# A hybrid decoder layer on eight cores: the last two plain chunks become a seventh pair of seven products

**Profiler page.** One profiled execution on the slowest core, in us unless ns is written; L12 is line 12 of the kernel. 1 busy time (PEld: TensorE's weight loads), 2 busy tenths in 40 slices (PEclk: granted clock), 3 DMA queues, 4 the chain that ended last, 5 costly groups with the idle time before them and its releaser, 6 DMA issues.

```text
span 286.2 us, 4801 instructions; the slowest of 8 cores (285.3 to 286.2 us)
## 1 busy us (share of the span) xinstructions
PE 276.4 (97%) x1379; PEld 227.7 (80%) x1379; DVE 192.8 (67%) x383; ACT 144.9 (51%) x308; POOL 14.1 (5%) x25
## 2 busy tenths in 40 slices
PE   7899999999999999999999999999999999999991
PEld 7689778888888888877887887788788788789881
DVE  2676775879989688759469368648846935529553
ACT  4776399948454535446268058238416614422030
POOL 0000200000000100001001002000100000001100
PEclk9999999999999999999999999999999999999999
DMA  6999999982987542233333422511205033733303
GB/s 127 318 311 326 334 283 320 267 261 78 230 254 256 157 130 82 91 130 110 112 73 112 111 73 66 157 37 39 74 0 147 3 96 124 176 119 113 110 23 124
DMA packets 16120, 42.62 MB, mean 149 GB/s; under 512 B 2016, under 2 KB 2144, under 8 KB 16096
## 3 DMA queue, kind: packets, MB, share of 16 engines
q1 hardware_dynamic: 15952, 42.32, 49.7%
q10 hardware_dynamic: 144, 0.00, 0.0%
HBM read 41.27 MB, written 1.05 MB: 148 GB/s over the span
## 4 chain that ended last, share of the span: by engine, by line
PE 83%; DMA 8%; DVE 2%; issue 2%; ACT 2%; SPq 1%; DVEq 0%; POOLq 0%; ACTq 0%
PE proj L797 38%; PE proj L668 26%; PE proj L891 8%; DMA biased<-w_blocks 5%; PE ps_state L736 4%; DMA stage<-first 3%; PE ps_pair L813 1%; PE proj L836 1%; PE ps_turn L721 1%; PE ps_turn L824 1%; SPq L509 1%; PE ps_pair L871 1%; PE ps_pair L868 1%; PE ps_pair L857 0%; ACT x_sb L1081 0%
## 5 line engine op out<-in xcount | busy, mean ns | idle before, releaser
L797 PE MATMUL proj<-w_sb,x_sb 128*128 128x512 f32 x504 | 120.0, 394 | 1.0 <-ACT tok L1100 0.7
L797 PEld LDWEIGHTS proj<-w_sb,x_sb 128*128 128x128 f32 x504 | 93.0, 188 | 22.3 <-issue 3.6
L668 PE MATMUL proj<-w_sb,x_sb 128*128 128x512 f32 x336 | 79.6, 393 | 0.3 <-DVE w_sb L1284 0.2
L668 PEld LDWEIGHTS proj<-w_sb,x_sb 128*128 128x128 f32 x336 | 62.1, 188 | 13.6 <-issue 0.9
L1081 ACT CAST x_sb<-stage 128x512 fp32r<-128x512 f32 x30 | 18.1, 622 | 34.2 <-DVE stage L1391 33.3
L1420 DVE TENSOR_TENSOR x_sb<-stage,x_sb 128x512 fp32r<-128x512 f32 x30 | 20.2, 689 | 18.2 <-ACT x_sb L1081 18.1
L647 POOL TENSOR_TENSOR rs<-zs,minus_half 128x1 f32<-128x1 f32 x16 | 10.6, 672 | 189.3 <-DVE zs L1355 189.3
L1391 DVE TENSOR_TENSOR stage<-stage,proj 128x512 f32<-128x512 f32 x12 | 8.2, 682 | 12.4 <-PE proj L761 12.4
L998 ACT ACTIVATE stage<-stage 128x1024 f32<-128x1024 f32 x13 | 13.8, 1058 | 5.3 <-DMA stage<-x_rows 5.3
L1284 DVE SCALAR_TENSOR_TENSOR w_sb<-stage,gain,w_sb 128x512 fp32r<-128x512 f32 x18 | 12.4, 747 | 3.0 <-ACT w_sb L1007 2.9
L736 PEld LDWEIGHTS ps_state<-kv_sb 128*128 128x128 f32 x112 | 13.7, 191 | 0.6
(11 more groups left out here) (191 smaller groups left out, 347.5 us busy)
## 6 DMA issues: line engine op xcount, KB each, us to landing
stage<-x_rows SPq DMA_DIRECT2D x16, 512.0 KB, 5.3
stage<-x_turned SPq DMA_DIRECT2D x24, 256.0 KB, 3.1
stage<-w_blocks SPq DMA_DIRECT2D x9, 512.0 KB, 8.1
kv_sb<-w_blocks SPq DMA_DIRECT2D x5, 512.0 KB, 6.8
stage<-w_out_att SPq DMA_DIRECT2D x4, 512.0 KB, 4.5
stage<-w_out_ret SPq DMA_DIRECT2D x4, 512.0 KB, 4.6
stage<-first SPq DMA_DIRECT2D x6, 256.0 KB, 7.7
biased<-w_pairs SPq DMA_DIRECT2D x3, 512.0 KB, 6.7
```

Source lines behind the costliest of these rows:

```text
L668: mm = nc.tensor.matmul(bank[:, 0:width], rows(xp, k), w_part(b, wp, k), start=(first and k == ks[0] and xp + wp == 0), stop=(last and k = ...
L797: mm = nc.tensor.matmul(bank[:, :], left(g, xp)[:, k, :], w_sb[:, RIGHT_SLOT[p], wp, k, :], start=(p in ("P1", "P5", "P2") and k == 0 and ...
```

**Old kernel.**

| | before |
|---|---|
| median of 3 runs | 287.52 us (287.06 to 287.82) |
| profiled execution, its own time | 288.01 us |
| span of its slowest core | 286.2 us (eight cores: 285.3 to 286.2) |
| PE busy (matmul) | 276.4 us, 97% of the span |
| DVE busy (VectorE) | 192.8 us, 67% |
| ACT busy (ScalarE) | 144.9 us, 51% |
| granted TensorE clock, mean of each core | 0.993 to 0.998 |
| chain that ended last | PE 83%, DMA 8%, DVE 2%, issue 2%, ACT 2% |
| moved by DMA | 42.62 MB, mean 149 GB/s |

**Reference program.**

```python
def retention(q, k, v):            # chunks of 128 rows, 4 heads of 128
    scores = einsum('bnihd,bnjhd->bnhij', qc, kc) * intra_decay
    inner = einsum('bnhij,bnjhe->bnihe', scores, vc)
    kv = einsum('bnjhd,hj,bnjhe->bnhde', kc, zeta, vc)   # k^T v of every chunk
    state = chunk_decay * state + kv_c                   # scan: all chunks before
    o = inner + einsum('bnihd,hi,bnhde->bnihe', qc, xi, prev)
    return group_norm(o)

def reference(x, g_pre, w_in, sinks, w_out, g_post):     # x 2048 x 1024
    h = rms_norm(x, g_pre)
    rq, rk, rv, rg, aq, ak, av, ag = split(h @ w_in)     # rq, rk, rv: 512 columns each
    ret = retention(rq, rk, rv) * silu(rg)
    att = swa_sink_attention(aq, ak, av, sinks) * silu(ag)
    return x + rms_norm(concat([ret, att]) @ w_out, g_post)
```

**Change tried.** The two plain chunks and all that served them (`plain`, `plain_state`, `keep_v`, `keep_k`, `x_high`, `x_low`, `h_high`, `h_low`) are gone, and there are seven pairs. The copies of turned tiles move from VectorE to ScalarE, as does the multiplication by the gain at the head of `t_make`. The weight sums T1 to T3 are made among the own units, the first pair's left sides follow at once, and the second pair's scales, its rows `a1` and its P1 side come ahead of the last tiles of T4.

```diff
-PLAIN = 2
-PAIRS = (EARLY - PLAIN) // 2
+PAIRS = EARLY // 2
...
-        t_pair = [flat(kv_sb[:, 1, :, :]) if j == 2 else kept_pair for j in range(HALF_KT)]
-        t_late = [s1_sb[:, :] if j == 2 else kept_late for j in range(HALF_KT)]
-        t_k = [kept_pair[:, 0:SEC], kept_pair[:, SEC:DM], kept_late, kept_pair[:, 0:SEC]]
+        t_pair = [(kept_pair, flat(k_t[:, :, :]))[j % 2] for j in range(HALF_KT)]
+        t_late = [(kept_late, s1_sb[:, :])[j % 2] for j in range(HALF_KT)]
+        t_k = [v_sb[:, 0, :], kept_pair[:, 0:SEC], kept_pair[:, SEC:DM], kept_late]
... SyncE: the loads
                 if PIECES[n] == ("w", 4, 1):
+                    load_t(0)
+                if PIECES[n] == ("w", 4, 3):
                     sp.dma_start(cst[:, C_CAUSAL:], consts[:, C_CAUSAL:]).then_inc(const_in, 16)
...
-                if PIECES[n] == ("w", 4, 3):
-                    load_t(0)
-                if PIECES[n] == ("w", 6, 3):
                     load_t(1)
-            load_rows(6)
+                if PIECES[n] == ("w", 6, 0):
+                    load_t(2)
+            load_t(3)
             load_a1(0)
             load_a2(0)
-            for j in range(3):
+            load_rows(4)
+            load_b1(0)
+            load_b2(0)
+            for j in range(HALF_KT):
                 load_t4(j)
... TensorE
             own_unit(6, 0)
+            spread_rho(0)
             own_unit(6, 1)
-            plain("v", 0)
             turn(7)
-            plain("v", 1)
+            product(nth_product("P1", 0) - 1)
             turn(8)
-            plain("k", 0)
-            spread_rho(0)
-            plain("k", 1)
-            plain_state(0)
-            product(0)
... ScalarE
+            def t_gain(j):
+                v1 = t_pair[j][:, SEC:DM]
+                act.wait_ge(t_pair_in[j], 16)
+                nc.scalar.activation(v1, v1, ACT.Copy, scale=gain[:, j:j + 1]).then_inc(t_gained, 1)
...
+            keep_turned(6)
+            t_high(3)
             x_square(4)
-            t_high(2)
-            h_high()
-            x_square(5)
-            keep_v(0)
-            t_high(3)
-            x_square(6)
-            keep_v(1)
-            for j in range(3):
-                t4_high(j)
             left_high("P1", 0)
             left_high("P5", 0)
             left_high("P6", 0)
-            x_square(7)
             left_high("P2", 0)
             left_high("P7", 0)
+            keep_turned(7)
+            x_square(5)
+            keep_turned(8)
             scale_p1(0)
-            t4_high(3)
-            x_square(8)
+            for j in range(3):
+                t4_high(j)
... VectorE, from the end of the own units on (t_make(0) and (1) stand further up)
+            w_low(6, 0)
+            w_low(6, 1)
+            t_make(2)
+            w_low(6, 2)
+            t_low(2)
+            w_low(6, 3)
+            row_var(3)
+            t_make(3)
+            pair_scales(0)
+            t_low(3)
             scale_rk(0)
-            x_low(3)
-            t_make(2)
-            t_low(2)
+            scale_a(0, 0)
+            scale_a(0, 1)
+            left_low("P1", 0)
+            make_s1(0)
+            make_s3(0)
+            left_low("P5", 0)
+            make_s2(0)
             scale_rk(1)
-            h_low()
+            left_low("P6", 0)
+            left_low("P2", 0)
+            left_low("P7", 0)
+            make_s4(0)
             row_var(4)
+            t4_make(0)
             row_var(5)
+            t4_make(1)
+            t4_low(0)
+            pair_scales(1)
+            t4_make(2)
+            t4_low(1)
+            scale_a(1, 0)
+            t4_make(3)
+            left_low("P1", 1)
...
```

More of the change, by code:

```diff
@@ L36 @@
 ROW_ORDER = [EARLY, EARLY + 1, PREV] + list(range(PREV))
-PLAIN = 2
-PAIRS = (EARLY - PLAIN) // 2
+PAIRS = EARLY // 2
 def chunk_a(s):
-    return OWN + PLAIN + 2 * s
+    return OWN + 2 * s
 def chunk_b(s):
@@ L102, in unit @@
     return UNITS.index((b, t)) + 1
[L106 to L111, removed]
 def nth_product(p, s):
@@ L134 @@
 PIECES = [("w", 2, 2), ("w", 2, 3), ("n", 0), ("n", 1)] + [("w", 3, p) for p in range(W_PIECES)] + [("n", 2)]
-PIECES += [("w", b, p) for b in range(4, len(BLOCKS)) for p in range(W_PIECES)]
-PIECES += [("x", 3), ("n", 3), ("h", 2), ("n", 4), ("n", 5)]
+PIECES += [("w", b, p) for b in range(4, len(BLOCKS)) for p in range(W_PIECES)] + [("n", 3)]
 HOMES = STAGES + 6
-HOME = [7, 8, 3, 0, 1, 2, 5, 6, 4] + [(3, 0, 1, 2, 4)[n % 5] for n in range(12)] + [1, 2, 4, 0, 1]
-A_STAGE, B_STAGE, N_STAGE = (HOME[PIECES.index(("n", n))] for n in (5, 3, 4))
-SPLIT = [("w", 2, 0), ("w", 2, 1)] + [p for p in PIECES if p[0] == "w"] + [("x", 3), ("h", 2)]
+HOME = [7, 8, 3, 0, 1, 2, 5, 6, 4] + [(3, 0, 1, 2, 4)[n % 5] for n in range(12)] + [1]
+A_PIECE, B_PIECE, N_PIECE = ("w", 6, 0), ("n", 3), ("w", 6, 3)
+A_STAGE, B_STAGE, N_STAGE = (HOME[PIECES.index(p)] for p in (A_PIECE, B_PIECE, N_PIECE))
+SPLIT = [("w", 2, 0), ("w", 2, 1)] + [p for p in PIECES if p[0] == "w"]
 OUT_PIECES = [(half, c, kp) for half in ("att", "ret") for c in range(2) for kp in range(2)]
@@ L370, in staged @@
                 return piece_home(n), (stage_in[HOME[n]], 16 * HOME[:n + 1].count(HOME[n]))
-            return stage[:, N_STAGE, :], (n_in, 16 * (piece[1] - 5))
+            return stage[:, N_STAGE, :], (n_in, 16 * (piece[1] - 3))
         def prev_late(part):
@@ L379, in x_part @@
             return x_sb[:, 2 * n + k // HALF_KT, part, k % HALF_KT, :]
-        def plain_part(i, part, k):
-            return x_sb[:, ((0, 1), (4, 2))[i][k // HALF_KT], part, k % HALF_KT, :]
         def prev_part(part, k):
@@ L431, in evacuated @@
                     "rv": (rv_kept, t + 1)}[BLOCKS[b]]
-        def plain_bank(kind, i):
-            return proj[(len(BANKED) + 2 + PLAIN_UNITS.index((kind, i))) % 4]
         def left(g, part):
-            return x_sb[:, (3, 0, 1, 2, 4)[g % X_SLOTS], part, :, :]
+            return x_sb[:, (4, 0, 1, 2, 3)[g % X_SLOTS], part, :, :]
         def left_free(g):
             if g == 0:
-                return unit_done, OWN_UNITS
+                return unit_done, unit(AKAV, OWN)
             if g < X_SLOTS:
-                return unit_done, OWN_UNITS + (3 if g < 3 else 4)
+                return unit_done, unit(RK, 0 if g < 3 else 1)
             return product_done, g - X_SLOTS + 1
@@ L477, in out_bank @@
         def out_bank(t, c):
-            return proj[(2, 3, 0, 1)[2 * t + c]]
+            chain, fifth, second = BANKS[PAIRS - 1]
+            return proj[(second, 3, chain, fifth)[2 * t + c]]
         OUT_UNITS = [(0, 0), (0, 1), (1, 0), (1, 1)]
@@ L521, in load @@
                 home = piece_home(n)
[L522 to L528, removed]
+                sp.dma_start(home, source(PIECES[n])).then_inc(stage_in[HOME[n]], 16)
             def load_t(j):
@@ L532, in load_t @@
                     sp.wait_ge(split_lo, nth_split(("w", 2, 3)))
-                elif j == 2:
-                    sp.wait_ge(split_lo, nth_split(("w", 6, 3)))
+                elif j == 1:
+                    sp.wait_ge(split_lo, nth_split(("w", 3, 3)))
                 else:
-                    sp.wait_ge(t_lo, 2 if j == 1 else 4)
+                    sp.wait_ge(t_lo, 2 * (j - 1))
                 sp.dma_start(t_pair[j], w_pairs[j, :, :]).then_inc(t_pair_in[j], 16)
@@ L540, in load_t4 @@
             def load_t4(j):
-                sp.wait_ge(t_lo, 2 * HALF_KT)
-                if j == 3:
-                    sp.wait_ge(t4_lo, 1)
+                if j == 0:
+                    sp.wait_ge(split_lo, nth_split(("w", 6, 2)))
+                else:
+                    sp.wait_ge(t_lo, 2 * (HALF_KT - 1))
                 sp.dma_start(t_k[j], w_k_late[j, :, :]).then_inc(t_k_in[j], 16)
             def load_rows(n):
-                sp.wait_ge(squared, n - OWN if n > 6 else 4 - OWN + 1)
+                if n == 4:
+                    sp.wait_ge(split_lo, nth_split(N_PIECE))
+                else:
+                    sp.wait_ge(squared, n - OWN)
                 sp.dma_start(stage[:, N_STAGE, :], source(("n", n))).then_inc(n_in, 16)
@@ L555, in load_a1 @@
                 if s == 0:
-                    sp.wait_ge(squared, 5 - OWN + 1)
+                    sp.wait_ge(split_lo, nth_split(A_PIECE))
                 else:
@@ L722, in turn, with add_state @@
                 mm.then_inc(turned, 1)
[L725 to L733, removed]
+            def add_state(s, i):
                 for h in range(RET_HEADS):
@@ L736, in add_state @@
                     mm = nc.tensor.matmul(ps_state[:, cols], k_sb[:, i, cols], v_sb[:, i, cols],
-                                          start=(first and h == 0), stop=last, skip_group_check=True)
+                                          start=(s + i + h == 0), stop=(s == PAIRS - 1), skip_group_check=True)
                 return mm
[L740 to L743, removed]
             def pair_state(s):
@@ L747, in pair_state @@
                 pe.wait_ge(va_kept, s + 1)
```

(195 more changed lines are left out.)

37 lines of the change are left out of this document (2 added, 35 removed).

**After the run.** The edit cost 1.2% of the run time.

| | before | after |
|---|---|---|
| median | 287.52 us (286.44 to 287.82, 5 runs) | 290.75 us (289.73 to 292.26, 5 runs) |
| ratio, 95% interval | | 1.0125 [1.0093, 1.0157] |
| span of the slowest core, profiled run | 286.2 us | 289.3 us (eight cores: 284.1 to 289.3) |
| PE busy | 276.4 us, 97% | 276.7 us, 96% |
| DVE busy | 192.8 us | 194.0 us |

The kernel became slower by 3.2 us. The page of the kernel after, its costliest groups of TensorE, answers to the earlier trace rows. Line 764 is `product`, line 649 `project`.

What follows compares the result with a forecast made beforehand. TensorE, busy in 97% of the span, was taken as the bound: 287.5 us less 2.8 for twelve products fewer, plus 0.5 for waits, gave 285.2 us, range 284.2 to 288.2, with chance 0.66 of faster.

Steps and rivals of the forecast that it cites:

- Twelve products fewer, 2.8 us: On TensorE: 96 products of four plain units go, 84 of one more pair come, at 0.237 us each, saving 2.8 us.
- 0.5 us for waits: At the start of the pairs: 0.3 us for P1's left side plus some 0.2 us more waiting on ScalarE's copy.
- P1 of the first pair just in time, 0.3 us: TensorE reaches P1 near 87.8 us, VectorE has its left side ready between 86 and 88 us; 0.3 us counted.
- 8 us more and 5.3 us less: VectorE ahead of P1: two weight sums add 8 us; turned copies, two gains and 1.57 us idle free 5.3 us.
- The wait for ScalarE's copy of a sum, 0.7 us and perhaps 0.2 more: TensorE's one wait around the change, 0.7 us on ScalarE's copy, stays and may grow by some 0.2 us.
- The other side that the prediction named: Late weight sums slip VectorE 3 us; P1, turn, P7 each stall 1 to 2 us: near 288.8 us; slower 0.17.

**Why the prediction was wrong.**

The prediction was 285.2 us, faster; measured were 290.75 us against 287.52 before, ratio 1.0125 [1.0093, 1.0157]: slower, and outside the range of 284.2 to 288.2 us.

**The main cause.** At the end of the first pair TensorE stood still for 3.64 us on the slowest core and then ran the product P3, twelve matrix multiplications, at the lower clock, in 5.46 us instead of 3.0. What it stood for was the sum `v_b`, which VectorE could not make because `s1` of the second pair stood ahead of it in its order and waited 4.40 us for the half `b2` of the next rows; `b2` had been held up in the DMA queue behind 512 KB of another chunk's rows, and those by a square on ScalarE. The change had moved that square, together with the copy of the last weight sum's fourth tile ahead of it, behind the left sides of the first pair's P4 and P3. With `b2` and its neighbour `a2` loaded ahead of those rows and nothing else altered, TensorE did not wait for `v_b`, and the kernel took 0.9932 [0.9910, 0.9954] of the time before; against the 1.0125 of the change as it was, that is 0.0193, or 5.5 us, for this one chain. The two ratios were taken on different chips, each beside the kernel before.

**Twelve products fewer, 2.8 us.** This term held. The counts fell from 840 to 828, and with the chain put right the kernel gains 0.0068 of 287.5 us, 2.0 us (1.3 to 2.6 by the interval). The prediction's net, after 0.5 us for waits, was 2.3 us.

**P1 of the first pair just in time, 0.3 us.** P1 did not wait, but neither of the two times that the prediction set against each other came true, and that they erred the same way was luck. It had TensorE come for P1 near 87.8 us, because it took 82.06 us, the time at which VectorE scaled the first rk unit, for that unit's end. The unit had ended near 80.1 us (72 products from 74.58 to 91.04 us, a third of them), and in the kernel after TensorE came at 85.10 us. It had P1's left side ready between 86 and 88 us; it was ready at 82.78 us. VectorE had more idle time to fill than the one gap that I had counted: in the 34 us ahead of the scaling of the first rk unit it stood idle for 6.3 us in the kernel before and for 1.2 us in the kernel after, and the scaling came at 79.47 us, 2.6 us earlier, where I had it slide back by 2 us (my own terms, 8 us more and 5.3 us less, make that 2.7).

**The wait for ScalarE's copy of a sum, 0.7 us and perhaps 0.2 more.** It measured 0.9 us in the same place, behind the same copy.

**The step that failed.** What could give the gain back was sought at the start of the pairs alone, in the products P1 and P7 and the turn between them, and priced at 0.5 us. The wait of P3 for `v_b`, at the end of the first pair, was put at nothing: the prediction did not follow the order of the loads into the second pair. It measured 3.64 us and made P3 2.5 us longer. The diff and the trace of the kernel before had the evidence. The fourth tile of T4 and the square behind it moved from ahead of the first pair's P4 and P3 sides to behind them, and SyncE loads the rows that wait for that square ahead of `b2`. In the kernel before VectorE had waited 1.64 us for the same `b2` with no cost to TensorE, and `v_b` was ready only some 0.5 us before P3 was due. The other side that the prediction named, weight sums made too late, did not happen: the four that are made ahead of P1 were done by 79.56 us.

**The clock was left out.** A wait was priced as its own length. With twelve unread products in the wait, so that TensorE was idle for at most 1.2 us when P3 came, with `b2` about as late, the ratio fell from 1.0125 to 1.0032 [1.0013, 1.0052]: about 2.7 us of the loss are the lower clock, and the rest, near 2.9 us, the wait itself. The split is rough: each ratio has its interval, and the filling cost time on cores that would have waited less than its 2.88 us. The Trainium skill, "TensorE: Matmul & The Clock Gate", section "HAM oscillation — how this bites in real kernels", tells of a matmul kernel whose waits for transfers make the next burst start at the lower clock. The trace agrees: a granted clock of 0.50 between 110 and 115 us, after a wait that a late transfer had caused.

**What the order of VectorE was worth.** With `v_b` made ahead of `s1`, the load as late as before, the kernel took 289.25 us in its one run: the wait was gone from P3 and stood before the next pair's P5, 2.39 us, by way of ScalarE, which had waited 4.04 us for the late `s1`. So the order of VectorE carried the lateness and was not its cause. With the square of chunk 6 moved up into idle time of ScalarE the kernel took 285.44 to 286.32 us in three runs. What separates the 2.0 us gained from the 2.8 us of multiplications saved may be a small wait that no core of the kernel before has. In the profile beside the ratio of 0.9932 TensorE stands still for 0.8 us on the slowest core ahead of the turn behind the first pair's P1 (0.4 us on the slowest core with the square moved), because the copy of the turned tile before it, which the change gave to ScalarE, stands there behind copies of left sides. The size fits, but no run took this wait away, so that its share is not shown.

**What to carry to other kernels.**

When a change moves work between engines, follow each queue that waits on that work, SyncE's too, and look at what stands behind the waiting instruction: a large load that waits for a small computation holds up every later load of its queue, and an engine that works in order passes that on. What counts is where a small instruction stands beside the work that the bounding engine waits for: the square kept its neighbour and its place in the queue, and was still 4 us later for TensorE. A wait in the old profile that costs nothing (here 1.64 us for `b2`) is a place to check first when a schedule is made tighter: ask how long after it the bounding engine was due (here some 0.5 us). Price an idle stretch of TensorE of some microseconds at more than its length, by what rows after a like one show.

**What the runs showed of the hardware.**

A short idle time cost the clock, and not evenly. In the kernel after, the core that waited 1.74 us ran P3 in 3.00 us, while cores that waited 2.06 and 2.42 us took 4.42 and 4.46 us and ended 2.5 us later or more (286.6 and 286.7 us against 284.1). But the length of the wait did not order the cost. In the kernel after, 3.64 us of waiting were followed by 5.46 us for P3, 4.11 us by 4.58. With `v_b` made first and the load still late, two cores waited 2.20 and 2.17 us ahead of the second pair's P5, and it took 3.00 us on the one and 4.48 us on the other. P3 on core 6, kernel after:

```profile
107.39 3.00 PE L764 MATMUL proj<-w_sb,x_sb 128*128 128x512 f32 x12 [1.74 <-DVE kv_sb L1391]
```

Twelve products whose result is thrown away (2.88 us of TensorE's time) made the kernel faster, from a ratio of 1.0125 to the kernel before to one of 1.0032, since they ran for the most part where TensorE would have been idle.
